# Opening of an eight-core streaming-encoder trunk: x in five pieces on one queue, block 0 in halves, six PSUM banks, and the sum of squares moved behind block 2

## The chip, the cores and the metric

The kernel runs on the 8 cores of one Trainium2 chip, as one program without talk between the cores. The metric is the device time of the slowest core in microseconds (us). Each core computes the 64 output tokens of one chunk; cores differ only in their inputs.

## The reference

The reference is a two-layer trunk in float32 over 512 tokens of width 1024:

```python
def rmsnorm(x, g):
    xf = x.astype(jnp.float32)
    y = xf * lax.rsqrt(jnp.mean(xf * xf, axis=-1, keepdims=True) + EPS)
    return (y * g.astype(jnp.float32)).astype(x.dtype)

def swiglu(x, w_gu, w_down):
    g, u = jnp.split(x @ w_gu, 2, axis=-1)
    return (jax.nn.silu(g) * u) @ w_down

for layer in range(DEPTH):
    h = h + 0.5 * swiglu(rmsnorm(h, ffn_norm[layer, 0]), ffn_w_gu[layer, 0], ffn_w_down[layer, 0])
    ...  # layer 0: RG-LRU block; layer 1: sliding-window attention
    h = h + 0.5 * swiglu(rmsnorm(h, ffn_norm[layer, 1]), ffn_w_gu[layer, 1], ffn_w_down[layer, 1])
    ...  # after layer 0: keys and values for layer 1
return rmsnorm(h, final_norm)
```

The change touches only the first `rmsnorm` and `swiglu` of layer 0. The feed-forward width is 2816.

## The kernel before

Each core needs its chunk and what comes ahead of it, so the first feed-forward block and part of the recurrence are computed for all 512 token columns (zero-padded in front); later stages work on 128 or 64 tokens. The state `h` lies as 8 tiles of 128 features by 512 tokens.

**The weights** come as one stream of blocks of [128, 1024] float32 (512 KB), in the order in which TensorE uses them. The SP queue loads all of them (L490), each into the place that was freed first, and waits for the user of what lay there before. For the first feed-forward block, a weight block n is then split in two: ScalarE rounds it to `w_hi` (L540), and VectorE or GpSimd subtracts to give the rest `w_lo` (L436). There are four slots for split blocks (`RING`). `rest_on_pool` names the blocks whose rest GpSimd makes: from block 4 on. Here blocks 0 to 3 are VectorE's.

**x times the norm's gain** is split in the same way: ScalarE makes `hg_hi` (L543, `gain_head`), VectorE `hg_lo` (L886, `gain_rest`). The factor 1/rms isn't in it; it is multiplied in when a PSUM bank is drained.

**A block on TensorE** (`ring_group`, L1355 on) is 8 k-tiles of three matmuls: `w_hi` by `hg_hi`, `w_hi` by `hg_lo`, `w_lo` by `hg_hi` (L1350, L1351, L1352), 24 matmuls of 512 columns into one bank. Blocks take turns over four banks (`BANKS`), so block 4 needs the drain of block 0.

**The first norm.** ScalarE squares the 8 tiles of x (L549, two buffers), VectorE adds them up (L882), TensorE sums over the partitions with one matmul by ones (L1364, `sum_prefix_squares`, after block 1), ScalarE takes the root (L553), VectorE inverts it (L892). Only then can VectorE drain block 0 and block 1 (L898). A pair of drains, the SiLU on ScalarE (L583), the product (L956), and its split (L587, L959) make one tile of the activation. Six such pairs and eight down-blocks make the first of three cycles (`PARTS`).

**The order of the opening** is written out by hand, engine by engine. SP: x tile 0, block 0, x tiles 1, 3, 5, 7, blocks 1 onward. ScalarE's queue: parameters, x tiles 2, 4, 6, tables. ScalarE and VectorE: as in the rows of their order below.

Of the kernel before, what the change touches and what calls it, by code (L numbers as in the profile page):

```python
# [41 lines left out]
BANKS = 4  # L42
PARTS = ((0, 6), (6, 8), (14, 8))
# [49 lines left out]


# [43 lines left out]

def chunk_ends(f):

    return {FFN[f] + sum(CHUNK_BLOCKS[:c + 1]) - 1: c for c in range(N_CHUNKS)}
# [15 lines left out]
def rest_on_pool(b):  # L157

    return RING <= b < XB[2]
# [28 lines left out]
def trunk_program(nc, x, params, weights, tables, out):  # L188
    with ExitStack() as ctx:
# [137 lines left out]
        x_loaded = [sem(f"x_loaded{t}") for t in range(DT)]  # L327
# [4 lines left out]
        lru_const_exp = sem("lru_const_exp")  # L332
        w_rounded = sem("w_rounded")
# [136 lines left out]
        def _(sp):  # L470
# [22 lines left out]
            sp.dma_start(h[:, 0, :], x[:, 0, :]).then_inc(x_loaded[0], 16)  # L493
            load(0)
            for t in range(1, DT, 2):
                sp.dma_start(h[:, t, :], x[:, t, :]).then_inc(x_loaded[t], 16)
# [35 lines left out]
        def _(act):  # L532
# [27 lines left out]
            for t in range(2, DT, 2):  # L560
                act.dma_start(h[:, t, :], x[:, t, :]).then_inc(x_loaded[t], 16)
            act.dma_start(tab[:, :], tables).then_inc(tables_loaded, 16)
            act.wait_ge(params_loaded, 16)
            for o in range(DT):
                act.wait_ge(x_loaded[o], 16)
                gain_head(V_FFN, o)
                if o == 0:
                    round_weights(-RING)
            round_weights(1 - RING)
            for o in range(DT):  # L570
                square(0, o)
                if o in (3, 7):
                    round_weights(2 + o // 4 - RING)
            act.wait_ge(consts_set, 2)
# [3 lines left out]
            for part, (first, tiles) in enumerate(PARTS):  # L578
                for t in range(tiles):
# [4 lines left out]
                    round_weights(b)  # L584
                    round_weights(b + 1)
# [287 lines left out]
        def _(dve):  # L873
# [21 lines left out]
            def drain_scaled(dst, b, g):  # L895

                dve.wait_ge(w_used, b + 1)
                nc.vector.tensor_tensor(dst, bank[g % BANKS][:, :], rstd[:, :], ALU.mult).then_inc(drained, 1)  # L898
# [37 lines left out]
            for o in range(DT):  # L936
                gain_rest(0, V_FFN, o)
                if o == 0:
                    split_weights(-RING)
# [8 lines left out]
            for part, (first, tiles) in enumerate(PARTS):  # L948
# [17 lines left out]
                for o in range(DT):  # L966
                    b = DOWN1[part] + o
                    dve.wait_ge(w_used, b + 1)
                    nc.vector.scalar_tensor_tensor(h[:, o, :], bank[b % BANKS][:, :], 0.5, h[:, o, :], ALU.mult,  # L969
# [368 lines left out]
        def _(pe):  # L1338
# [16 lines left out]
            def ring_group(b, k_tiles, x_hi, x_lo, ready):  # L1355

                if b >= BANKS:
                    pe.wait_ge(drained, b + 1 - BANKS)
                wait_rest(pe, b)
                group(weight_slot(b), bank[b % BANKS], k_tiles, x_hi, x_lo, ready, w_used)  # L1360

# [5 lines left out]

            pe.wait_ge(consts_set, 3)
            for part, (first, tiles) in enumerate(PARTS):
# [398 lines left out]
```

## Time and profile before

| | us |
|---|---|
| Median of 3 timed runs | 784.16 (784.01 to 784.17) |
| The profiled execution | 785.45 |
| Its span, slowest core (core 5) | 783.3 |
| Spans of the eight cores | 777.1 to 783.3 |
| TensorE matmuls busy | 743.5 (95%) |
| VectorE, ScalarE, GpSimd busy | 314.2, 259.0, 165.7 |
| HBM read | 164.96 MB |

The span runs from the first to the last instruction of a core; the time of an execution holds what lies around it as well. Times in the rows below are microseconds from the start of the core's span. PE is TensorE's matmuls, DVE is VectorE, ACT is ScalarE, POOL is GpSimd, SP is SyncE, which issues loads. What stands in square brackets in a row is the idle time of the engine ahead of it, and what ended it. The end of a matmul is modelled and overlaps the next, so the pace is read from start to start.

### The profile page before, as it was taken

Reading aid. Unit: us, or ns where it says so; the run is one execution under the profiler, and the core shown is the slowest. Engines: PE = TensorE matmul, PEld = TensorE weight load, DVE = VectorE, ACT = ScalarE, POOL = GpSimd, SP = SyncE. Lnnn points to the kernel's source line nnn. Section 1 sums busy time; section 2 is a strip of 40 time slices with the busy share of each in tenths; the row PEclk is TensorE's granted clock in tenths of the full one; section 3 lists DMA queues with packets and bytes.
Section 4 is the critical chain, followed back from the end, with each engine's and each line's share of the span. In section 5 each row is a group of like instructions: output and inputs, shape, how many; then the busy total and the mean of one; then the engine's idle time right before and its main releaser. Section 6 shows DMA issues by size and latency. Waiting matters only on the chain.

```text
span 783.3 us, 8041 instructions; the slowest of 8 cores (777.1 to 783.3 us)
## 1 busy us (share of the span) xinstructions
PE 743.5 (95%) x3170; PEld 502.7 (64%) x3170; DVE 314.2 (40%) x434; ACT 259.0 (33%) x347; POOL 165.7 (21%) x80
## 2 busy tenths in 40 slices
PE   3999999999999999999999998999999999999775
PEld 2788788888888888878766644788443344633221
DVE  3753214433311333343667768987013112221101
ACT  4642223323212232234337685786000002310001
POOL 0174453554443544444000000000000000000000
PEclk9999999999999999999999999999999999999998
DMA  8993333323323231011892699999999999999993
GB/s 240 328 323 113 114 110 106 108 82 106 102 87 108 84 105 30 25 55 54 232 343 96 187 336 300 289 325 333 330 344 317 341 315 344 325 332 340 316 342 98
DMA packets 47604, 165.74 MB, mean 212 GB/s; under 512 B 6224, under 2 KB 6352, under 8 KB 47568
## 3 DMA queue, kind: packets, MB, share of 16 engines
q1 hardware_dynamic: 46320, 163.99, 65.0%
q10 hardware_dynamic: 1248, 1.25, 0.6%
q8 instruction: 25, 0.41, 0.2%
q14 instruction: 11, 0.09, 0.0%
HBM read 164.96 MB, written 0.26 MB: 211 GB/s over the span
## 4 chain that ended last, share of the span: by engine, by line
PE 84%; DMA 9%; DVE 4%; ACT 1%; issue 1%; SPq 1%; DVEq 0%; ACTq 0%
PE bank L1350 16%; PE bank L1352 16%; PE bank L1351 16%; PE bank L1422 7%; PE bank L1397 7%; PE bank L1409 5%; PE bank L1436 5%; DMA raw_early<-weights_dram 4%; PE bank L1466 3%; DMA h<-weights_dram 3%; PE bank L1440 2%; DMA raw_ring<-weights_dram 2%; PE bank L1514 1%; PE bank L1515 1%; PE bank L1481 1%
## 5 line engine op out<-in xcount | busy, mean ns | idle before, releaser
L1350 PE MATMUL bank<-hg_hi,w_hi 128*128 128x512 f32 x416 | 164.7, 396 | 12.7 <-DVE w_lo L436 12.7
L1352 PE MATMUL bank<-hg_hi,w_lo 128*128 128x512 f32 x416 | 162.6, 391 | 0.0
L1351 PE MATMUL bank<-hg_lo,w_hi 128*128 128x512 f32 x416 | 162.6, 391 | 0.0
L436 POOL TENSOR_TENSOR w_lo<-raw_early,w_hi 128x1024 fp32r<-128x1024 f32 x30 | 75.0, 2506 | 109.3 <-ACT w_hi L540 109.2
L1350 PEld LDWEIGHTS bank<-hg_hi,w_hi 128*128 128x128 f32 x416 | 78.6, 189 | 30.0 <-issue 13.3
L1351 PEld LDWEIGHTS bank<-hg_lo,w_hi 128*128 128x128 f32 x416 | 78.6, 189 | 17.2 <-issue 1.0
L1352 PEld LDWEIGHTS bank<-hg_hi,w_lo 128*128 128x128 f32 x416 | 78.5, 189 | 16.6
L436 POOL TENSOR_TENSOR w_lo<-raw_first,w_hi 128x1024 fp32r<-128x1024 f32 (+1 forms) x27 | 62.8, 2327 | 77.6 <-ACT w_hi L540 77.6
L898 DVE TENSOR_TENSOR tmp<-bank,norms 128x512 f32<-128x512 f32 x44 | 30.2, 691 | 118.3 <-PE bank L1352 118.2
L1350 PE MATMUL bank<-act_hi,w_hi 128*128 128x512 f32 x176 | 68.7, 390 | 1.3 <-DVE act_lo L959 1.3
L1352 PE MATMUL bank<-act_hi,w_lo 128*128 128x512 f32 x176 | 68.5, 389 | 0.0
L1351 PE MATMUL bank<-act_lo,w_hi 128*128 128x512 f32 x176 | 68.5, 389 | 0.0
L513 POOL TENSOR_TENSOR rs<-mean_sq,minus_half 128x1 f32<-128x1 f32 x6 | 4.2, 702 | 266.0 <-DVE mean_sq L1181 253.8
L540 ACT ACTIVATE w_hi<-raw_early 128x1024 fp32r<-128x1024 f32 x37 | 38.6, 1052 | 60.7 <-PE bank L1352 55.1
L540 ACT ACTIVATE w_hi<-raw_first 128x1024 fp32r<-128x1024 f32 (+1 forms) x29 | 28.9, 996 | 69.0 <-PE bank L1352 69.0
L969 DVE SCALAR_TENSOR_TENSOR h<-bank,h 128x512 f32<-128x512 f32 x24 | 16.6, 692 | 85.4 <-PE bank L1352 85.4
L959 DVE TENSOR_TENSOR act_lo<-tmp,act_hi 128x512 fp32r<-128x512 f32 x22 | 42.8, 1945 | 17.4 <-ACT act_hi L587 17.4
L583 ACT ACTIVATE tmp<-tmp 128x512 f32<-128x512 f32 x22 | 13.9, 632 | 86.0 <-DVE tmp L898 86.0
L1436 PE MATMUL bank<-rounded_view 128*128 128x512 f32 (+1 forms) x120 | 39.2, 377 | 0.0
L1350 PEld LDWEIGHTS bank<-act_hi,w_hi 128*128 128x128 f32 x176 | 33.0, 188 | 8.9 <-DVE act_lo L959 2.1
L1352 PEld LDWEIGHTS bank<-act_hi,w_lo 128*128 128x128 f32 x176 | 33.0, 188 | 6.9
L1351 PEld LDWEIGHTS bank<-act_lo,w_hi 128*128 128x128 f32 x176 | 33.0, 188 | 6.8
(252 smaller groups left out, 962.0 us busy)
## 6 DMA issues: line engine op xcount, KB each, us to landing
raw_early<-weights_dram SPq DMA_DIRECT2D x93, 512.0 KB, 13.1
raw_act<-weights_dram SPq DMA_DIRECT2D x48, 512.0 KB, 13.7
raw_ring<-weights_dram SPq DMA_DIRECT2D x46, 512.0 KB, 15.2
raw_hg<-weights_dram SPq DMA_DIRECT2D x40, 512.0 KB, 11.1
raw_more<-weights_dram SPq DMA_DIRECT2D x30, 512.0 KB, 15.9
h<-weights_dram SPq DMA_DIRECT2D x24, 512.0 KB, 19.0
raw_first<-weights_dram SPq DMA_DIRECT2D x22, 512.0 KB, 3.8
raw_first<-weights_dram SPq DMA_DIRECT2D x8, 384.0 KB, 19.1
```

Of the source, the lines that this page charges most:

```text
L436: unit.tensor_tensor(lo[:, cols], raw(b)[:, cols], hi[:, cols].bitcast(F32), ALU.subtract).then_inc(done, 1)
L540: nc.scalar.activation(weight_slot(n)[0][:, cols], raw(n)[:, cols], ACT.Copy).then_inc(w_rounded, 1)
L898: nc.vector.tensor_tensor(dst, bank[g % BANKS][:, :], rstd[:, :], ALU.mult).then_inc(drained, 1)
L959: nc.vector.tensor_tensor(actv_lo[:, t, :], tmp[:, 3, :], actv_hi[:, t, :].bitcast(F32), ALU.subtract).then_inc(act_split, 1)
L1350: nc.tensor.matmul(dst, hi, x_hi[:, k, :], start=(k == 0), stop=False)
L1351: nc.tensor.matmul(dst, hi, x_lo[:, k, :], start=False, stop=False)
L1352: mm = nc.tensor.matmul(dst, lo, x_hi[:, k, :], start=False, stop=(k == k_tiles - 1))
L1397: mm = nc.tensor.matmul(dst[n * CHUNK:(n + 1) * CHUNK, 0:cols], x[:, k, :], raw(b)[:, at:at + cols], start=(k == 0), stop=(k == DT - 1))
L1409: mm = nc.tensor.matmul(dst[n * CHUNK:(n + 1) * CHUNK, :], x[:, k0 + n, :], raw(b)[:, n * HALF:(n + 1) * HALF], start=(k0 == 0), stop=(k0 ...
L1422: mm = nc.tensor.matmul(dst[:, 0:cols], x[:, k, :], raw(b)[:, at:at + cols], start=(k == 0), stop=(k == k_tiles - 1))
L1436: nc.tensor.matmul(dst[:, 0:cols], band_x_hi[:, k, :], w[:, at:at + cols], start=(k == 0 and i == 0), stop=False)
L1466: mm = nc.tensor.matmul(gate_bank(hb, n)[:, :], raw(GATE[hb])[:, at:at + P], lru_x[:, (2 * hb + k) % 4, :], start=(k == 0), stop=(k == 1))
```

## The change

Loads: x comes in five pieces (tiles 0, 1, 2 and 3, 4 and 5, 6 and 7), all on the SP queue, with the two halves of block 0 between them; the tables are loaded by ScalarE's queue after the rounding of block 1. Block 0 is rounded and subtracted in halves, the first after x tile 0, the second after x tile 3, and its first four k-tiles wait for the first half alone. TensorE starts with 26 matmuls of 128 columns on the constant `ones`, into bank 5. The first feed-forward block takes turns over six banks. The sum of squares stands behind block 2. The rests of blocks 2 and 3 are made by GpSimd. The roundings of blocks 4 and 5 stand ahead of the root on ScalarE.

```diff
 BANKS = 4
+FIRST_BANKS = 6
 PARTS = ((0, 6), (6, 8), (14, 8))
...
+WARM_MATMULS = 26
...
+X_PIECES = ((0, 1), (1, 2), (2, 4), (4, 6), (6, 8))
+X_PIECE = [n for n, (first, last) in enumerate(X_PIECES) for _ in range(first, last)]
...
 def rest_on_pool(b):
-    return RING <= b < XB[2]
+    return 2 <= b < XB[2]
...
         k_turned = sqsum[:, :].rearrange("p (v a t) -> p v a t", v=KV_HEADS, a=2)
-        x_loaded = [sem(f"x_loaded{t}") for t in range(DT)]
+        x_loaded = [sem(f"x_loaded{n}") for n in range(len(X_PIECES))]
...
-            sp.dma_start(h[:, 0, :], x[:, 0, :]).then_inc(x_loaded[0], 16)
-            load(0)
-            for t in range(1, DT, 2):
-                sp.dma_start(h[:, t, :], x[:, t, :]).then_inc(x_loaded[t], 16)
+            def load_x(n):
+                tiles = slice(*X_PIECES[n])
+                sp.dma_start(h[:, tiles, :], x[:, tiles, :]).then_inc(x_loaded[n], 16)
+            load_x(0)
+            sp.dma_start(raw(0)[:, 0:HALF], weights[0, :, 0:HALF]).then_inc(first_half_loaded, 16)
+            load_x(1)
+            load_x(2)
+            sp.dma_start(raw(0)[:, HALF:BLK], weights[0, :, HALF:BLK]).then_inc(raw_loaded[PLACE[0]], 16)
+            load_x(3)
+            load_x(4)
             for b in range(1, N_BLOCKS):
                 load(b)
...
             act.dma_start(vec[:, :], params).then_inc(params_loaded, 16)
             act.wait_ge(consts_set, 1)
             nc.scalar.activation(warm[:, :], ones[:, 0:1], ACT.Copy)
-            for t in range(2, DT, 2):
-                act.dma_start(h[:, t, :], x[:, t, :]).then_inc(x_loaded[t], 16)
-            act.dma_start(tab[:, :], tables).then_inc(tables_loaded, 16)
             act.wait_ge(params_loaded, 16)
             for o in range(DT):
-                act.wait_ge(x_loaded[o], 16)
+                act.wait_ge(x_loaded[X_PIECE[o]], 16)
                 gain_head(V_FFN, o)
                 if o == 0:
-                    round_weights(-RING)
+                    act.wait_ge(first_half_loaded, 16)
+                    nc.scalar.activation(weight_slot(0)[0][:, 0:HALF], raw(0)[:, 0:HALF],
+                                         ACT.Copy).then_inc(first_half_rounded, 1)
+                if o == 3:
+                    act.wait_ge(raw_loaded[PLACE[0]], 16)
+                    nc.scalar.activation(weight_slot(0)[0][:, HALF:BLK], raw(0)[:, HALF:BLK],
+                                         ACT.Copy).then_inc(w_rounded, 1)
             round_weights(1 - RING)
+            act.dma_start(tab[:, :], tables).then_inc(tables_loaded, 16)
             for o in range(DT):
                 square(0, o)
                 if o in (3, 7):
                     round_weights(2 + o // 4 - RING)
+            round_weights(0)
+            round_weights(1)
             act.wait_ge(consts_set, 2)
             root(0)
...
                     n = first + t
                     act.wait_ge(drained, b + 1)
                     nc.scalar.activation(tmp[:, 1, :], tmp[:, 0, :], ACT.Silu).then_inc(silu_done, 1)
-                    round_weights(b)
-                    round_weights(b + 1)
+                    if b:
+                        round_weights(b)
+                        round_weights(b + 1)
                     act.wait_ge(act_product, n + 1)
                     nc.scalar.activation(actv_hi[:, t, :], tmp[:, 3, :], ACT.Copy).then_inc(act_rounded, 1)
                     if n == PARTS[0][1]:
...
             def drain_scaled(dst, b, g):
                 dve.wait_ge(w_used, b + 1)
-                nc.vector.tensor_tensor(dst, bank[g % BANKS][:, :], rstd[:, :], ALU.mult).then_inc(drained, 1)
+                nc.vector.tensor_tensor(dst, bank[g % FIRST_BANKS][:, :], rstd[:, :], ALU.mult).then_inc(drained, 1)
             lc_steps = [0]
...
             for o in range(DT):
                 gain_rest(0, V_FFN, o)
                 if o == 0:
-                    split_weights(-RING)
+                    dve.wait_ge(first_half_rounded, 1)
+                    hi, lo = (w[:, 0:HALF] for w in weight_slot(0))
+                    nc.vector.tensor_tensor(lo, raw(0)[:, 0:HALF], hi.bitcast(F32),
+                                            ALU.subtract).then_inc(first_half_split, 1)
+                if o == 3:
+                    dve.wait_ge(w_rounded, 1)
+                    hi, lo = (w[:, HALF:BLK] for w in weight_slot(0))
+                    nc.vector.tensor_tensor(lo, raw(0)[:, HALF:BLK], hi.bitcast(F32),
+                                            ALU.subtract).then_inc(w_rest_dve, 1)
             split_weights(1 - RING)
             for o in range(DT):
                 add_square(0, o)
...
                 for o in range(DT):
                     b = DOWN1[part] + o
                     dve.wait_ge(w_used, b + 1)
-                    nc.vector.scalar_tensor_tensor(h[:, o, :], bank[b % BANKS][:, :], 0.5, h[:, o, :], ALU.mult,
+                    nc.vector.scalar_tensor_tensor(h[:, o, :], bank[b % FIRST_BANKS][:, :], 0.5, h[:, o, :], ALU.mult,
                                                    ALU.add).then_inc(drained, 1)
                     if last and o:
                         add_square(1, o - 1)
...
             def ring_group(b, k_tiles, x_hi, x_lo, ready):
-                if b >= BANKS:
-                    pe.wait_ge(drained, b + 1 - BANKS)
-                wait_rest(pe, b)
-                group(weight_slot(b), bank[b % BANKS], k_tiles, x_hi, x_lo, ready, w_used)
+                if b >= FIRST_BANKS:
+                    pe.wait_ge(drained, b + 1 - FIRST_BANKS)
+                if b:
+                    wait_rest(pe, b)
+                group(weight_slot(b), bank[b % FIRST_BANKS], k_tiles, x_hi, x_lo, ready, w_used)
             def sum_prefix_squares(norm):
                 pe.wait_ge(sq_summed, 9 * (norm + 1))
...
                                  ).then_inc(rms_summed, 1)
+            def first_ready(k):
+                pe.wait_ge(hg_split, k + 1)
+                if k == 0:
+                    pe.wait_ge(first_half_split, 1)
+                if k == DT // 2:
+                    wait_rest(pe, 0)
             pe.wait_ge(consts_set, 3)
+            for _ in range(WARM_MATMULS):
+                nc.tensor.matmul(bank[5][:, 0:P], ones[:, :], ones[:, :], start=True, stop=True)
             for part, (first, tiles) in enumerate(PARTS):
                 for n in range(2 * tiles):
                     b = GU1[part] + n
-                    ring_group(b, DT, hgv_hi, hgv_lo, lambda k: pe.wait_ge(hg_split, k + 1))
-                    if b == 1:
+                    ring_group(b, DT, hgv_hi, hgv_lo, (lambda k: pe.wait_ge(hg_split, k + 1)) if b else first_ready)
+                    if b == 2:
                         sum_prefix_squares(0)
                 for o in range(DT):
                     b = DOWN1[part] + o
```

On ScalarE, at the start, the order is before:

```order
L543 ACTIVATE hg_hi<-h,vec 128x512
L540 ACTIVATE w_hi<-raw_early 128x1024
L543 ACTIVATE hg_hi<-h,vec 128x512 x7
L540 ACTIVATE w_hi<-raw_early 128x1024
L549 ACTIVATE sq<-h 128x512 x4
L540 ACTIVATE w_hi<-raw_early 128x1024
L549 ACTIVATE sq<-h 128x512 x4
L540 ACTIVATE w_hi<-raw_early 128x1024
L553 ACT_TABLE_LOAD
```

and after (L562 is `gain_head`, L585 and L589 the halves of block 0, L559 the rounding of the other blocks, L568 the square, L572 the root):

```order
L562 ACTIVATE hg_hi<-h,vec 128x512
L585 ACTIVATE w_hi<-raw_early 128x512
L562 ACTIVATE hg_hi<-h,vec 128x512 x3
L589 ACTIVATE w_hi<-raw_early 128x512
L562 ACTIVATE hg_hi<-h,vec 128x512 x4
L559 ACTIVATE w_hi<-raw_early 128x1024
L592 DMA tab<-tables_dram 128x520
L568 ACTIVATE sq<-h 128x512 x4
L559 ACTIVATE w_hi<-raw_early 128x1024
L568 ACTIVATE sq<-h 128x512 x4
L559 ACTIVATE w_hi<-raw_early 128x1024 x3
L572 ACT_TABLE_LOAD
```

Block 0's rounding is in two parts, the tables' load moved behind block 1's rounding, and blocks 3, 4 and 5 are rounded in a row ahead of the root.

On VectorE, from the split of x up to the first drains, before:

```order
L886 SCALAR_TENSOR_TENSOR hg_lo<-h,vec,hg_hi 128x512 x7
L436 TENSOR_TENSOR w_lo<-raw_early,w_hi 128x1024
L882 TENSOR_TENSOR norms<-norms,sq 128x512 x4
L436 TENSOR_TENSOR w_lo<-raw_early,w_hi 128x1024
L882 TENSOR_TENSOR norms<-norms,sq 128x512 x4
L436 TENSOR_TENSOR w_lo<-raw_early,w_hi 128x1024
L892 RECIPROCAL norms<-norms 128x512
```

and after:

```order
L972 TENSOR_TENSOR w_lo<-raw_early,w_hi 128x512
L912 SCALAR_TENSOR_TENSOR hg_lo<-h,vec,hg_hi 128x512 x4
L448 TENSOR_TENSOR w_lo<-raw_early,w_hi 128x1024
L908 TENSOR_TENSOR norms<-norms,sq 128x512 x8
L918 RECIPROCAL norms<-norms 128x512
```

The two subtractions among the additions are gone; GpSimd has seven of them in a row at its start instead of five.

On TensorE, around the sum of squares, before:

```order
L1352 MATMUL bank1<-hg_hi,w_lo 128x512
L1364 MATMUL bank7<-norms,ones 128x512
L1350 MATMUL bank2<-hg_hi,w_hi 128x512
L1351 MATMUL bank2<-hg_lo,w_hi 128x512
L1352 MATMUL bank2<-hg_hi,w_lo 128x512
```

and after:

```order
L1386 MATMUL bank2<-hg_hi,w_lo 128x512
L1399 MATMUL bank7<-norms,ones 128x512
L1384 MATMUL bank3<-hg_hi,w_hi 128x512
L1385 MATMUL bank3<-hg_lo,w_hi 128x512
L1386 MATMUL bank3<-hg_hi,w_lo 128x512
```

The sum stands one block later. The numbers in bank7 and bank3 are PSUM banks.

## Rows read from the trace of the kernel before

**Rows 1.** Busy time by stretch, core 5 (start:end, length, busy per engine, clock, DMA).

```profile
34.06:384.17 350.11, 348.84 (x1538) 288.13 (x1537) 124.78 (x159) 106.55 (x131) 160.50 (x66) 1.00 0.35 108
420.00:430.00 10.00, 10.00 (x38) 6.87 (x37) 8.45 (x11) 5.49 (x7) 0.00 (x0) 1.00 0.00 0
500.00:600.00 100.00, 100.00 (x401) 62.58 (x400) 49.64 (x51) 40.18 (x46) 1.59 (x3) 1.00 1.00 328
```

**Rows 2.** Spans and granted clock of two cores.

```profile
core 2: 777.6 us, clock 0.996
...
core 5: 783.3 us, clock 0.994
```

**Rows 3.** Timeline of core 2: first drain, second sum (start, us, engine line).

```profile
31.89 1.29 DVE L898 TENSOR_TENSOR tmp<-bank,norms 128x512 f32<-128x512 f32 x2
...
381.78 1.02 PE L1364 MATMUL bank<-norms,ones 128*128 128x512 f32 x2
```

**Rows 4.** Timeline of core 5: two pairs of drains, second sum.

```profile
34.25 1.29 DVE L898 TENSOR_TENSOR tmp<-bank,norms 128x512 f32<-128x512 f32 x2
...
39.61 1.28 DVE L898 TENSOR_TENSOR tmp<-bank,norms 128x512 f32<-128x512 f32 x2
...
384.17 1.02 PE L1364 MATMUL bank<-norms,ones 128*128 128x512 f32 x2
```

**Rows 5.** DMA queues in 0:10, then 10:20; q1 is SP's, q10 ScalarE's.

```profile
q1 hardware_dynamic: 497, 1.18, 47.2%
q10 hardware_dynamic: 444, 0.63, 27.5%
...
q1 hardware_dynamic: 883, 2.56, 83.3%
q10 hardware_dynamic: 276, 0.49, 17.6%
```

**Rows 6.** Timelines of ScalarE and then VectorE, core 5, opening.

```profile
2.63 1.12 ACTq L562 DMA_DIRECT2D tab<-tables_dram  x1
...
15.26 1.95 ACT L543 ACTIVATE hg_hi<-h,vec 128x512 fp32r<-128x512 f32 x3 [1.14 <-DMA h<-x_dram]
18.00 1.06 ACT L540 ACTIVATE w_hi<-raw_early 128x1024 fp32r<-128x1024 f32 x1 [0.79 <-DMA raw_early<-weights_dram]
...
22.29 1.04 ACT L540 ACTIVATE w_hi<-raw_early 128x1024 fp32r<-128x1024 f32 x1
...
19.10 1.23 DVE L436 TENSOR_TENSOR w_lo<-raw_early,w_hi 128x1024 fp32r<-128x1024 f32 x1 [1.00 <-ACT w_hi L540]
20.24 3.07 DVE L882 TENSOR_TENSOR norms<-norms,sq 128x512 f32<-128x512 f32 x4
```

**Rows 7.** Timeline of TensorE, core 5: block 1, the sum, block 2.

```profile
20.38 0.50 PE L1350 MATMUL bank<-hg_hi,w_hi 128*128 128x512 f32 x1 [0.28 <-DVE w_lo L436]
...
25.73 0.39 PE L1352 MATMUL bank<-hg_hi,w_lo 128*128 128x512 f32 x1
27.64 1.12 PE L1364 MATMUL bank<-norms,ones 128*128 128x512 f32 x2 [1.52 <-DVE norms L882]
...
28.83 0.39 PE L1351 MATMUL bank<-hg_lo,w_hi 128*128 128x512 f32 x1
```

**Rows 8.** Timeline of TensorE, core 3: start of block 1.

```profile
21.33 0.50 PE L1350 MATMUL bank<-hg_hi,w_hi 128*128 128x512 f32 x1 [2.28 <-DVE w_lo L436]
...
22.05 0.63 PE L1352 MATMUL bank<-hg_hi,w_lo 128*128 128x512 f32 x1
22.48 0.63 PE L1350 MATMUL bank<-hg_hi,w_hi 128*128 128x512 f32 x1
...
25.04 0.43 PE L1350 MATMUL bank<-hg_hi,w_hi 128*128 128x512 f32 x1
```

**Rows 9.** One tile's and one line's instructions, whole run, ns min/median/max.

```profile
L436 POOL TENSOR_TENSOR w_lo<-raw_early,w_hi x30: 2420/2425/2883, 36.7 to 371.0; 128x1024 fp32r<-128x1024 f32 x30
...
L956 DVE TENSOR_TENSOR tmp<-tmp x22: 691/692/2946, 35.6 to 335.4; 128x512 f32<-128x512 f32 x22
```

More of the change, by code:

```diff
@@ L332, in trunk_program @@
         lru_const_exp = sem("lru_const_exp")
+        first_half_loaded = sem("first_half_loaded")
+        first_half_rounded = sem("first_half_rounded")
+        first_half_split = sem("first_half_split")
         w_rounded = sem("w_rounded")
```

## The prediction, made before the change was run

> **What bounds the kernel now.** I read the busy time by stage first [rows 1]. The reader is to see three stages. From 34 to 384 us, the feed-forward cycles over all 512 tokens, TensorE is busy 348.8 of 350.1 us and DMA has spare time. Then DMA goes quiet while buffers are still held (420 to 430 us: 0 GB/s), and from 440 us to the end it is full (500 to 600 us: share 1.00, 328 GB/s). The second look is at two cores [rows 2 to 4], because the eight cores start unequally and so try out what an earlier start is worth. Core 2 drains its first bank at 31.89 us, core 5 at 34.25; core 2 reaches the second sum of squares (L1364) at 381.78, core 5 at 384.17. That is 349.89 and 349.92 us: what is won ahead of the first drain is still there at 384 us. Behind it lie 395.8 and 399.1 us, a stage whose loads are issued as the earlier stages release buffers, so it moves with them. The third look is at the opening itself, the only place that the edit touches: loads [rows 5], ScalarE and VectorE [rows 6], TensorE [rows 7].
>
> In the opening, block 1 is late, not block 0. Its load has landed at 18.00, when ScalarE starts to round it (1.06); VectorE subtracts (19.10 to 20.33); TensorE starts at 20.38, 0.28 us after it had finished block 0 [rows 6, 7]. Block 1 keeps TensorE to 25.96 (last matmul 25.73 plus a spacing of 0.23). Then it idles to 27.64 for the sum of squares, 1.68 us, and the sum's matmul holds it to 28.60 (28.83 less 0.23), 0.96 us. I call the landing of block 1 W.
>
> **The loads.** In W what counts is how many bytes lie ahead of block 1's end. Before: x and blocks 0 and 1 are 2.10 + 0.52 + 0.52 MB, and the ACT queue carries parameters and tables, 0.07 + 0.27, beside them: 3.48 MB. After, the tables are issued behind the rounding of block 1: 3.22 MB. From 10 to 20 us both queues moved 2.56 + 0.49 MB, 305 GB/s [rows 5], so 0.27 MB are 0.9 us: W goes from 18.0 to about 17.1. One bound is the SP queue doing no better alone than it did beside the other (below, +3.1 us). The other is that longer runs for six of the eight x tiles let the opening go at 305 GB/s throughout, where the first 10 us moved only 1.81 MB: 3.22 MB would then pass some 3.5 us earlier than now. I take 0.9, which needs no new rate.
>
> **Halves, warm-up and piecewise x.** Block 0 can start once x tile 0 and a half block are there, but block 1 starts at W + 2.38 whatever block 0 does. The last x piece lies 0.52 MB ahead of W, 1.7 us at 305 GB/s, so at 15.4. Two gains at 0.65 (1.95 for three) and a VectorE pass of about as much bring it to 17.4, three matmuls to 18.1, against block 1's start at 19.5. So an earlier start of block 0 is worth nothing by itself: it takes the place of the former 0.28 us of idle with more idle. The 26 warm matmuls have 128 columns; the sum's matmul of the same type has 512 and took 0.96 [rows 7], so a quarter, 0.24, at full clock and 0.48 at half: 6.2 to 12.5 us, with half clock for the first four some 8 us, to about 9. Even the long end leaves 5.5 us of block 0 done by 18. Cost 0, hidden by W.
>
> **The sum of squares behind block 2.** This is where the time is. TensorE goes from block 1 straight to block 2: the idle 1.68 goes, the 0.96 stays but lies behind block 2. What is late next is the rest of block 2, now on GpSimd. ScalarE rounds it at 22.29 to 23.33 [rows 6]; 0.15 for the hand-over; GpSimd takes 2.42 to 2.88 where VectorE took 1.23 [rows 9]: ready at 25.90 to 26.36, against 25.96. The table's DMA issue now stands on ScalarE ahead of the squares. It took 1.12 before [rows 6]; VectorE's first addition waits only to 20.24, and two squares are then ready unless the issue lasts over 0.7 us, so up to 0.4 more. The wait is 0 to 0.8, and I take 0.2. Net 1.68 - 0.2 = 1.5 us.
>
> One row speaks against the new neighbour: VectorE's multiply of two SBUF tiles takes 0.69 as a rule and 2.95 once [rows 9], beside a subtraction on GpSimd. Additions 4 to 7 are such an operation and now run beside block 2's rest. The Trainium skill ("GPSIMD Engine Reference", Specifications) says that GpSimd shares its SBUF interface with VectorE and that VectorE instructions with two SBUF inputs are the ones that suffer. By the uncontended row the last addition ends near 27; by rule and long row near 29. Either is before 31.6, when the matmul asks for it, so the sum stays. Block 3's rest, rounded behind square 7, moves from about 31 to 32.1 in the same way, and block 3 starts at 26.16 + 5.46 + 0.96 = 32.6: thin, but free.
>
> **Six banks.** The first drain came 6.61 us after the sum's matmul began (27.64 to 34.25). The matmul now begins at 31.6 by the old W, so the first drain is at 38.2, ends at 38.9, and block 4 starts at 38.05. With four banks block 4 would wait 0.85 us; with six the first to need a freed bank is block 6, at 49.0. Its weights are the next in line: ScalarE rounds them behind the second SiLU. The first pair's drains came 5.36 us before the second's (34.25, 39.61 [rows 4]), with two roundings in between that now precede the root, so the second pair is drained from 43.6 or earlier, block 6 is rounded by 45.9 and subtracted by 48.7. It is on time, with 0.3 us or, without those roundings, about 2. Cost 0.
>
> **Sum.** 0.9 + 1.5 = 2.4 us. The profiled execution ran 785.45 us (span 783.3 and 2.2 around it), so 783.05; it stands 1.3 above the median of 784.16. The same 2.4 off the median gives **781.8 us**.
>
> **Rivals.**
> - The clock falls in block 0. On core 3 a pause of 2.28 us ahead of block 1 was followed by matmuls 0.43 apart (22.05 to 22.48) instead of 0.23: 1.2 instead of 2.4 GHz, by nine spacings 1.7 us in all [rows 8]. There the wait for the sum hid it; now nothing does but the 0.2 of block 2's wait. The gain would be 2.4 - 1.5 = 0.9: 783.3. For it: block 0 now starts earlier and pauses several times for x. Against it: by the arrivals above no pause passes 1.5 us, and core 5 had a pause of 1.68 and came back with 0.23. The Trainium skill ("TensorE: Matmul & The Clock Gate", What's actually happening) has idle time lower the clock and activity release it; core 3's rows agree.
> - One queue is slower than two. The SP queue carried 1.18 MB in its first 10 us and 2.56 in the next [rows 5]. If it does no better alone, its 3.15 MB up to block 1 pass at 10 + 1.97/0.256 = 17.7 us, where the 2.36 MB before passed at 14.6 and landed at 18.0. W would be 3.1 later, the result 1.6 slower: 785.8. It decides from the point where W is 1.5 us late. Against it: from 10 us on, while the ACT queue ran dry, the SP queue rose and took the whole rate. The Trainium skill ("DMA: Bandwidth & Descriptors", Queues, rings and completion order) lets each DMA engine take turns between the queues with work, so that one queue alone would have all of it. No run here yet shows that for the first 10 us.
> - The last stage eats it. DMA is full from 440 us on, and core 5's 399.1 against core 2's 395.8 us shows that it isn't rigid; if it ended by a shared limit of the memory, the gain would be 0: 784.2. Against it: its bytes wait for buffers, shown by 420 to 430 us at 0 GB/s.
> - The opening goes at 305 GB/s: the gain is 2.4 + 2.6 = 5: 779.2.
>
> **How the numbers follow.** Forecast 0.56, with its own range 780.6 to 782.8; clock 0.14; last stage 0.12; slower queue 0.10; fast opening 0.08. The range leaves out the far ends of the last two: 779.9 to 785.1. A change under 0.2%, 1.6 us, can't be told from none here. Faster: 0.53 of the forecast and 0.08, 0.61. Slower: 0.07 of the queue. Same: the rest, 0.32.
>
> **What would show it.** In the profile after: block 1's rounding starts at 16 to 17.5 on core 5; TensorE has no idle of over 0.5 us between block 1 and block 2; L1399 stands behind block 2; the first drain is later than before by about 3 us and the second sum of squares (the end of the first feed-forward part) is earlier by 2.4; the additions beside GpSimd take over 0.69. I am wrong if block 1's rounding starts later than 18, if block 1's matmuls are 0.43 apart, if TensorE waits on GpSimd for blocks 2, 3 or 6, or if 384 us becomes 382 and the end stays.

## The result, and the profile after

The changed kernel takes 779.93 us (median of 4 runs, 779.32 to 780.24); the kernel before takes 784.10 (784.01 to 784.17). The ratio is 0.9944, 95% interval 0.9933 to 0.9956: 4.2 us or 0.56% faster. The forecast was 2.4 us faster, 781.8. The direction was right, but the forecast size was little more than half of what came: 779.93 lies below the forecast's own 780.6 to 782.8 and at the very edge of the whole range, 779.9 to 785.1.

A later comparison of the same two kernels on another chip gave 780.07 against 784.20, ratio 0.9953 (0.9941 to 0.9966). So the gain is 3.7 to 4.4 us.

The spans of the changed kernel's cores, to be held against [rows 2]:

```profile
core: us from the first to the last instruction, mean granted TensorE clock
core 0: 778.0 us, clock 0.996
core 1: 776.1 us, clock 0.998
core 2: 777.1 us, clock 0.994
core 3: 777.8 us, clock 0.994
core 4: 777.6 us, clock 0.994
core 5: 776.2 us, clock 0.997
core 6: 775.7 us, clock 0.997
core 7: 775.8 us, clock 0.998
```

The cores have drawn together: 2.3 us between the shortest and the longest, where before it was 6.2 (777.1 to 783.3).

ScalarE of the changed kernel, core 5, which answers to [rows 6], then VectorE of the same core from 30 us on, which answers to [rows 4], then TensorE, which answers to [rows 7]. The columns are start, duration, engine and line; in brackets idle time and what ended it:

```profile
16.24 0.34 ACTq L592 DMA_DIRECT2D tab<-tables_dram  x1
16.28 1.04 ACT L559 ACTIVATE w_hi<-raw_early 128x1024 fp32r<-128x1024 f32 x1
...
20.55 1.05 ACT L559 ACTIVATE w_hi<-raw_early 128x1024 fp32r<-128x1024 f32 x1
...
26.09 2.94 ACT L559 ACTIVATE w_hi<-raw_early 128x1024 fp32r<-128x1024 f32 x3
...
36.33 1.29 DVE L924 TENSOR_TENSOR tmp<-bank,norms 128x512 f32<-128x512 f32 x2
...
39.72 1.28 DVE L924 TENSOR_TENSOR tmp<-bank,norms 128x512 f32<-128x512 f32 x2
...
16.60 0.50 PE L1384 MATMUL bank<-hg_hi,w_hi 128*128 128x512 f32 x1 [1.08 <-DVE hg_lo L912]
...
18.64 0.50 PE L1384 MATMUL bank<-hg_hi,w_hi 128*128 128x512 f32 x1 [0.36 <-DVE w_lo L448]
...
29.82 1.02 PE L1399 MATMUL bank<-norms,ones 128*128 128x512 f32 x2
...
379.63 1.02 PE L1399 MATMUL bank<-norms,ones 128*128 128x512 f32 x2
```

Block 1's rounding starts at 16.28 (was 18.00), block 1 on TensorE at 18.64 (20.38). Block 2 and the sum follow with no bracket: the 1.52 us in which TensorE waited for the sum of squares are gone. The first drain is 2.1 us later than before (36.33 against 34.25; the prediction had about 3), the second sum of squares 4.5 us earlier (379.63 against 384.17).

The same milestones over all cores, each a mean of eight with the lowest and highest. W is the start of block 1's rounding, the second sum is L1364 before and L1399 after, the tail is the span less the start of the second sum:

| | W | second sum | second sum less W | tail |
|---|---|---|---|---|
| before | 17.29 (15.6 to 19.0) | 383.46 | 366.15 to 366.18 | 396.8 |
| after | 15.82 (15.2 to 16.3) | 379.22 | 363.35 to 363.47 | 397.6 |

The third column is the useful one: it is the same on every core within 0.12 us, so differences of a tenth can be read from it, where whole times scatter by a microsecond. The second sum came 4.24 us earlier: 1.47 from W and 2.77 from the distance. The forecast had 0.9 and 1.5. So the distance holds 1.2 us or so that no term of the forecast names.

It stands near the end of the stage. This is VectorE of core 0 in the kernel before, at the end of the third cycle (22nd pair of blocks), and GpSimd and TensorE at the same place:

```profile
332.33 0.69 DVE L898 TENSOR_TENSOR tmp<-bank,norms 128x512 f32<-128x512 f32 x1 [4.75 <-PE bank L1352]
333.50 2.96 DVE L956 TENSOR_TENSOR tmp<-tmp 128x512 f32<-128x512 f32 x1 [0.47 <-DVE tmp L898]
337.15 0.69 DVE L959 TENSOR_TENSOR act_lo<-tmp,act_hi 128x512 fp32r<-128x512 f32 x1 [0.70 <-ACT act_hi L587]
...
333.47 2.44 POOL L436 TENSOR_TENSOR w_lo<-raw_early,w_hi 128x1024 fp32r<-128x1024 f32 x1 [1.79 <-ACT w_hi L540]
...
336.67 0.39 PE L1352 MATMUL bank<-act_hi,w_lo 128*128 128x512 f32 x1
337.90 0.50 PE L1350 MATMUL bank<-act_hi,w_hi 128*128 128x512 f32 x1 [0.84 <-DVE act_lo L959]
```

And the same place in the changed kernel, VectorE and then GpSimd:

```profile
330.73 0.69 DVE L924 TENSOR_TENSOR tmp<-bank,norms 128x512 f32<-128x512 f32 x1 [4.75 <-PE bank L1386]
331.53 0.69 DVE L990 TENSOR_TENSOR tmp<-tmp 128x512 f32<-128x512 f32 x1
332.92 2.16 DVE L993 TENSOR_TENSOR act_lo<-tmp,act_hi 128x512 fp32r<-128x512 f32 x1 [0.70 <-ACT act_hi L613]
...
331.87 2.66 POOL L448 TENSOR_TENSOR w_lo<-raw_early,w_hi 128x1024 fp32r<-128x1024 f32 x1 [1.79 <-ACT w_hi L559]
```

The long product of [rows 9] isn't a curiosity at the side. The last down projection waits for what comes behind it, so it stands on TensorE's path. Before, the product started 1.17 us after the drain's start, 0.03 after GpSimd's subtraction began, and took 2.96. After, it started 0.80 behind the drain, 0.34 ahead of GpSimd, and took 0.69; GpSimd's subtraction now stretches `act_lo` instead, which ends 4.35 us behind the drain's start instead of 5.51. TensorE's step of 1.23 us (336.67 to 337.90, a spacing being 0.23) has gone. GpSimd's subtraction starts 1.14 us behind the drain in both kernels, so it is VectorE's own start that moved, by 0.37 us, in code that the change does not touch. The rule quoted in the prediction (the Trainium skill, "GPSIMD Engine Reference", Specifications: VectorE instructions with two SBUF inputs suffer beside GpSimd) agrees with the product's 2.96 us and with the 2.16 us of `act_lo`. The product that starts first overlaps GpSimd for its last 0.35 us and keeps its 0.69; GpSimd then takes 2.66 instead of 2.44.

### The profile page after: what moved, and what is told of

Same layout as the page of the kernel before. It is cut to its first block, busy times and chain, and to the rows that moved or that the text cites. A ratio compares the mean times of both kernels' runs of the same rounds, so it can differ in the third digit from the quotient of the medians.

```text
span 778.0 us, 8146 instructions; the slowest of 8 cores (775.7 to 778.0 us)
## 1 busy us (share of the span) xinstructions
PE 749.6 (96%) x3222; PEld 508.7 (65%) x3222; DVE 312.7 (40%) x433; ACT 259.0 (33%) x348; POOL 170.5 (22%) x82
## 4 chain that ended last, share of the span: by engine, by line
PE 86%; DMA 9%; DVE 3%; ACT 1%; issue 1%; SPq 1%; DVEq 0%; ACTq 0%
PE bank L1384 17%; PE bank L1385 17%; PE bank L1386 17%; PE bank L1466 7%; PE bank L1441 7%; DMA raw_early<-weights_dram 6%; PE bank L1453 5%; PE bank L1480 5%; PE bank L1510 3%; DMA h<-weights_dram 3%; PE bank L1484 2%; PE bank L1558 1%; PE bank L1559 1%; PE bank L1525 1%; SPq L507 0%
## 5 line engine op out<-in xcount | busy, mean ns | idle before, releaser
L448 POOL TENSOR_TENSOR w_lo<-raw_early,w_hi 128x1024 fp32r<-128x1024 f32 x32 | 79.6, 2494 | 103.2 <-ACT w_hi L559 103.2
L1386 PEld LDWEIGHTS bank<-hg_hi,w_lo 128*128 128x128 f32 x416 | 78.1, 188 | 16.3
L559 ACT ACTIVATE w_hi<-raw_early 128x1024 fp32r<-128x1024 f32 x36 | 37.5, 1051 | 55.6 <-PE bank L1386 55.1
L559 ACT ACTIVATE w_hi<-raw_first 128x1024 fp32r<-128x1024 f32 (+1 forms) x29 | 28.9, 996 | 69.0 <-PE bank L1386 69.0
L993 DVE TENSOR_TENSOR act_lo<-tmp,act_hi 128x512 fp32r<-128x512 f32 x22 | 43.0, 1953 | 17.2 <-ACT act_hi L613 17.2
L608 ACT ACTIVATE tmp<-tmp 128x512 f32<-128x512 f32 x22 | 13.9, 633 | 83.4 <-DVE tmp L924 83.4
```

Source lines behind the costliest of these rows:

```text
L448: unit.tensor_tensor(lo[:, cols], raw(b)[:, cols], hi[:, cols].bitcast(F32), ALU.subtract).then_inc(done, 1)
L559: nc.scalar.activation(weight_slot(n)[0][:, cols], raw(n)[:, cols], ACT.Copy).then_inc(w_rounded, 1)
L993: nc.vector.tensor_tensor(actv_lo[:, t, :], tmp[:, 3, :], actv_hi[:, t, :].bitcast(F32), ALU.subtract).then_inc(act_split, 1)
L1386: mm = nc.tensor.matmul(dst, lo, x_hi[:, k, :], start=False, stop=(k == k_tiles - 1))
```

## Experiments

The first group asks where the 0.37 us comes from. The change puts other instructions ahead of this one on VectorE: the rest of block 0 is now two halves, the rests of blocks 2 and 3 are gone, so one fewer in all (433 instructions instead of 434). If the delay hangs on the place of an instruction in VectorE's stream, one short instruction more or less must move it.

**One tiny instruction more in the changed kernel**

```diff
+            nc.vector.memset(mean_sq[:, 7:8], 0.0)    # start of VectorE's stream
```

> After the change, with one more VectorE instruction at its start (a memset of one unused column, which nothing waits for). In the profile before, VectorE's product of the 22nd pair (L956) started 0.37 us late and then took 2.95 us beside a subtraction on GpSimd; TensorE lost 1.1 us. After, that product starts in time and takes 0.69. Theory A: the lateness hangs on the position of the instruction in VectorE's stream (a fetch of its code at that point; the change took one VectorE instruction away ahead of it). Then one instruction more brings the late product back: it takes over 2.9 us, the second sum of squares comes 1.1 us later relative to the rounding of block 1 (364.5 to 364.6 instead of 363.4 us), and the time is about 781.0. Theory B: it hangs on six banks or on where drains stand against GpSimd's subtractions. Then nothing changes: 363.4 and 779.9.

**The same in the kernel before**

> The kernel before, with the same one more VectorE instruction. Theory A: the late start moves to the instruction ahead of the product, a drain that waits 4.75 us for TensorE anyway; the product takes 0.69, the second sum of squares comes 365.0 us behind the rounding of block 1 instead of 366.17, and the time is 1.1 to 1.2 below the kernel before, 783.0. Theory B: nothing changes, 366.17 and 784.1.

VectorE of core 0, end of the third cycle, in the changed kernel with one instruction more:

```profile
330.29 0.69 DVE L924 TENSOR_TENSOR tmp<-bank,norms 128x512 f32<-128x512 f32 x1 [4.75 <-PE bank L1387]
331.45 2.96 DVE L991 TENSOR_TENSOR tmp<-tmp 128x512 f32<-128x512 f32 x1 [0.47 <-DVE tmp L924]
335.11 0.69 DVE L994 TENSOR_TENSOR act_lo<-tmp,act_hi 128x512 fp32r<-128x512 f32 x1 [0.70 <-ACT act_hi L613]
```

and in the kernel before with one more:

```profile
332.05 0.69 DVE L898 TENSOR_TENSOR tmp<-bank,norms 128x512 f32<-128x512 f32 x1 [4.75 <-PE bank L1353]
332.84 0.69 DVE L957 TENSOR_TENSOR tmp<-tmp 128x512 f32<-128x512 f32 x1
334.24 2.15 DVE L960 TENSOR_TENSOR act_lo<-tmp,act_hi 128x512 fp32r<-128x512 f32 x1 [0.70 <-ACT act_hi L587]
```

The two kernels have exchanged their rows. In the changed kernel the distance went to 364.46 to 364.61 (from 363.35 to 363.47), in the kernel before to 364.98 to 365.12 (from 366.15 to 366.18). The times: 783.96 against 786.77 for before on that chip, ratio 0.9960 (0.9945 to 0.9975), and 785.51, ratio 0.9985 (0.9975 to 0.9995). So a memset of one column makes the kernel before 1.2 us faster. That the place in the stream decides is shown, and the traces of all fourteen kernels agree. The profile counts 151 VectorE instructions ahead of this product in the five kernels in which it is late and long: the kernel before, the three below that change only its loads or its order, and the changed kernel with one more. In the nine others, the changed kernel and its other variants and the kernel before with one more, it counts 150, 152 or 153, and the product takes 0.69.

Why an instruction at such a place is late is not shown. An 8 KB transfer on the instruction queue q14 moves with the place too: on core 0 it starts at 334.2 us in the kernel before and at 323.2 with one instruction more. That would fit a fetch of code. But it starts 0.7 us behind the start of the late product, and in the changed kernel 1.1 us behind a product that is in time (332.6), so it is not a transfer that the product waited for, and no run here separates the causes.

**The loads alone**: x in pieces, one queue and the late tables, block 0 still whole and behind x tile 0, in the kernel before

> The kernel before with the new order of loads alone: x in pieces of 1, 1, 2, 2, 2 tiles on the SP queue, block 0 whole behind x tile 0, tables behind the rounding of block 1; all else as before. Theory 1 (fewer bytes ahead of block 1, 0.27 MB): rounding of block 1 starts 0.9 us earlier on each core, spread over cores as before (15.6 to 19.0), time 783.2. Theory 2 (one queue keeps the DMA engines together, less lag between them): the start is 1.5 earlier in the mean, 2.7 earlier on the latest core (at most 16.3 us), the cores lie within about 1 us, and the time is 782.2 to 782.6.

786.16, ratio 0.9988 (0.9978 to 0.9998): 0.9 us. W was 15.41 to 16.45 (mean 15.87), the distance 366.15 to 366.20. So W came 1.4 us earlier in the mean and lies within 1.04 us over the cores, and the distance did not move. That is the second theory's start, not the first's 0.9; how one queue brings it about is not shown. A good part of the gain didn't reach the end; I come back to that below.

**The order alone**: sum behind block 2, six banks, blocks 4 and 5 rounded ahead of the root, in the kernel before

```diff
-                    if b == 1:
+                    if b == 2:
                         sum_prefix_squares(0)
...
+            round_weights(0)
+            round_weights(1)
             act.wait_ge(consts_set, 2)
             root(0)
...
-                    round_weights(b)
-                    round_weights(b + 1)
+                    if b:
+                        round_weights(b)
+                        round_weights(b + 1)
```

> The kernel before with the order of the first cycles changed alone: the sum of squares follows block 2 instead of block 1, six PSUM banks, blocks 4 and 5 rounded ahead of the root instead of behind the first SiLU. Loads, block 0 and the rests stay as before, so VectorE's instructions keep their positions. Theory (order worth 1.6 us, the rest of the 2.8 is the late product at the end of the third cycle): from the rounding of block 1 to the second sum of squares 366.15 - 1.6 = 364.5 us, the product L956 still takes some 2.95 us at the 22nd pair, ratio near 0.998. Rival (the order removes all of the 2.8 us, and the product with it): 363.4, ratio near 0.9965.

781.15 against 782.90, ratio 0.9976 (0.9966 to 0.9986): 1.9 us. The distance was 364.35 to 364.45 on six cores (365.15 and 365.65 on two cores, where block 0, without warm matmuls ahead of it, ran at 1.2 GHz for most of its length and ended late), and the late product was in its place:

```profile
330.14 0.69 DVE L902 TENSOR_TENSOR tmp<-bank,norms 128x512 f32<-128x512 f32 x1 [4.75 <-PE bank L1356]
331.31 2.97 DVE L960 TENSOR_TENSOR tmp<-tmp 128x512 f32<-128x512 f32 x1 [0.47 <-DVE tmp L902]
```

The order is worth 1.77 us of distance and doesn't touch the product. The rival, 363.4, is out.

**The same order with blocks 4 and 5 rounded late**, behind the first SiLU as before

> As the run before it, but blocks 4 and 5 are rounded behind the first SiLU, where the kernel before had them. Theory (the early rounding is what lets the sum move back at all): TensorE ends block 3 some 20 us after the rounding of block 1 and waits for block 4's rest, which GpSimd starts only behind the first SiLU and a rounding, some 4.5 us; the distance from the rounding of block 1 to the second sum of squares is then about 369 us, ratio near 1.0035. Rival (GpSimd is early enough anyway, and the early rounding is not needed): distance under 366.2, ratio at or under 0.999.

788.84, ratio 1.0083 (1.0066 to 1.0099): 6 us slower than the kernel before, the distance 371.1 to 373.1. TensorE of core 0 at the start of block 4:

```profile
36.76 0.39 PE L1353 MATMUL bank<-hg_hi,w_lo 128*128 128x512 f32 x1
42.04 0.79 PE L1351 MATMUL bank<-hg_hi,w_hi 128*128 128x512 f32 x1 [4.90 <-POOL w_lo L437]
42.64 0.63 PE L1352 MATMUL bank<-hg_lo,w_hi 128*128 128x512 f32 x1
43.06 0.63 PE L1353 MATMUL bank<-hg_hi,w_lo 128*128 128x512 f32 x1
```

The theory's pause is there (4.90 us for GpSimd's rest, 4.5 expected), and a second cost that the expectation left out: behind the pause matmuls stand 0.42 apart, 1.2 GHz, on every core. The early roundings are what makes the later sum possible.

**The sum back behind block 1**, in the changed kernel

> After the change, with the sum of squares behind block 1 again. GpSimd makes the rest of block 2 beside the additions, which end at 26.94 on core 0 (rounding of block 1 at 16.07), while block 1 ends at about 24.03. Theory: TensorE idles about 2.9 us for the sum, so the second sum of squares comes 366.3 us behind the rounding of block 1 instead of 363.4, and the time is 782.8, 2.9 above after. Rival: the earlier root and drains give something back later; then less than 2 us are lost.

786.96, ratio 1.0004 (0.9993 to 1.0015): the changed kernel's whole gain is lost, where 2.9 us were expected. TensorE of core 0:

```profile
23.54 0.39 PE L1386 MATMUL bank<-hg_hi,w_lo 128*128 128x512 f32 x1
26.71 1.13 PE L1399 MATMUL bank<-norms,ones 128*128 128x512 f32 x2 [2.79 <-DVE norms L908]
27.27 0.99 PE L1384 MATMUL bank<-hg_hi,w_hi 128*128 128x512 f32 x1
28.07 0.63 PE L1385 MATMUL bank<-hg_lo,w_hi 128*128 128x512 f32 x1
28.49 0.63 PE L1386 MATMUL bank<-hg_hi,w_lo 128*128 128x512 f32 x1
28.92 0.63 PE L1384 MATMUL bank<-hg_hi,w_hi 128*128 128x512 f32 x1
```

With the rest of block 2 on GpSimd, the additions run beside it and the sum's matmul starts 10.90 us behind W instead of 9.64, 1.3 us later (2.79 us of waiting instead of 1.52). Two cores have the expected 366.3. The other six fell to 1.2 GHz behind the pause, as core 0 here, and have 367.8 to 369.2. The parts of the change need each other: the rests may go to GpSimd only when the sum has gone back.

**Four banks**, in the changed kernel

```diff
-FIRST_BANKS = 6
+FIRST_BANKS = 4
```

> After the change, over four PSUM banks. On core 0 the first drain ended at 36.9 us and block 4 would start at 36.0, so TensorE waits 0.9 us for bank 0 and then goes on without another wait: distance from block 1's rounding to the second sum 364.3 instead of 363.4. If the pause shifts the drains' meeting with GpSimd elsewhere, more. Time 0.9 above after, ratio 0.9955. Rival: the banks are worth nothing, 363.4.

781.21, ratio 0.9959 (0.9945 to 0.9972), not to be told from the changed kernel by the time; the distance can tell them apart, 364.43 to 364.54, 1.07 more. TensorE of core 0 waits 0.77 us for the first drain; the prediction had worked out 0.85:

```profile
36.77 0.50 PE L1384 MATMUL bank<-hg_hi,w_hi 128*128 128x512 f32 x1 [0.77 <-DVE tmp L924]
```

**The rests of blocks 2 and 3 back on VectorE**, in the changed kernel

```diff
-    return 2 <= b < XB[2]
+    return RING <= b < XB[2]
```

> After the change, with the rests of blocks 2 and 3 on VectorE again, where they took 1.23 instead of 2.45 us. Block 2's rest is ready 1.2 us earlier, but block 1 ends only at 7.96 us behind its rounding, so at most 0.07 us of wait go; the additions end later, at 9.6 us behind the rounding, while the sum's matmul asks at 13.6. Theory: distance 363.3 to 363.4, ratio 0.9944: that the rests moved is worth nothing. Two more VectorE instructions ahead put the late fetch two instructions forward, on a drain that waits anyway. Rival: the additions are late for the sum, distance over 364.

781.53, ratio 0.9955 (0.9936 to 0.9973); distance 363.20 to 363.29, 0.15 less. This part of the change costs 0.15 us of distance instead of bringing anything, too little for the time to show: with it the sum's matmul starts 13.61 us after W on core 0, without it 13.41.

**Tables issued early, on the second queue**, in the changed kernel

> After the change, with the tables' load (0.27 MB) back at ScalarE's queue at the start, beside x; x stays on the SP queue. Theory 1 (bytes ahead of block 1): its rounding starts 0.9 us later than after (mean over cores 16.7 instead of 15.8), the second sum of squares likewise, and the distance between the two stays 363.4. Theory 2 (one queue keeps cores and DMA engines together): the mean is 16.7 and the spread over cores stays within 1.2 us. Rival: with a second queue busy the spread of before (15.6 to 19.0) comes back. The time is 0.3 to 0.9 us above after, a ratio to before of 0.9948 to 0.9956.

780.84, ratio 0.9955 (0.9940 to 0.9970). W was 15.54 to 17.00, mean 16.39, 0.57 later than in the changed kernel instead of the 0.9 expected, and the spread over the cores of before did not come back; the time does not tell them apart. On core 7 block 0 fell to 1.2 GHz behind a step of 2.53 us between two matmuls, ended late, and the distance there was 364.26.

**No warm matmuls**

> After the change, without the 26 warm matmuls. Block 0 is over 1.2 us ahead of block 1 with them. Theory (they are hidden and needless): block 0's first matmuls are 0.43 apart instead of 0.23, it ends up to 1 us later but still ahead of block 1, and the distance from block 1's rounding to the second sum of squares stays 363.4; time as after, ratio 0.9944. Rival (they keep the clock up through block 0's pauses): block 1's matmuls start 0.43 apart on some or all cores, the distance is 364.5 to 365.3 there, ratio 0.9955 to 0.9965.

780.46, ratio 0.9949 (0.9929 to 0.9969). Block 0 began with 0.43 between matmuls instead of 0.23, and the distance stayed 363.36 to 363.43 on six cores: the slower block 0 is hidden, as W comes later. On two cores it was not quite hidden (363.63 and 363.99); block 1 ran at 0.23 there too, but started late.

**The changed kernel again**

> The changed kernel itself, on the same chip and in the same rounds as the next run, so that the two can be compared. The ratio to before was 0.9944; if the parts found so far add up (product of the 22nd pair 1.2 us, order of sum and blocks 1.6, loads 0.9 to 1.5), it is 0.9945 to 0.9955 here too, the distance from block 1's rounding to the second sum of squares is 363.4 and the rounding starts between 15.2 and 16.5 us.

This is the repeat named at the start: 0.9953, distance 363.35 to 363.45, W 14.81 to 16.49.

**Blocks 0 and 1 interleaved**: the changed kernel with both blocks in halves, their k-tiles in turns, the rests of 2 and 3 on VectorE, block 6 rounded ahead of the root, the sum behind block 3

> A version that uses what the runs showed: after the change TensorE still idles about 5 us in all before block 1, because block 1 is loaded, rounded and split whole behind x. Here block 1 comes in halves as well, its first half ahead of x tile 2, TensorE takes k-tiles 0 and 1 of block 0, then of block 1, then 2 and 3 of each, then the rest of each; blocks 2 and 3 have their rests made by VectorE, block 2 ahead of the squares, the sum of squares stands behind block 3, and block 6 is rounded ahead of the root. Theory (TensorE's work in the opening is the bound once block 1 doesn't wait for its last byte): blocks 0 and 1 are 48 matmuls of 0.23 us, 10.9 us from about 9.4, with small waits done at 20.3 to 21.3 instead of 24.0, so the second sum of squares comes 2.7 to 3.7 us earlier than after (375.5 to 376.5 on the mean core) and the time is 2.5 to 3.5 below after (ratio to before 0.990 to 0.991). Rivals: the root is one block later, so block 6 waits for its rounding or for its bank: then 1 to 3 us are given back at 47 us. Or the last stage keeps part: then the second sum moves by 3 and the time by less than 2.

778.95, ratio 0.9941 (0.9928 to 0.9954), against 0.9953 for the changed kernel on the same chip: 1.1 us better by the medians, though the intervals overlap. The second sum of squares came at 377.6 in the mean, 1.4 us earlier than the changed kernel's 379.0 there; 2.7 to 3.7 were expected. Where it fell short can be seen in the loads: on core 0 TensorE has no idle from 12.5 us on, but until then it waits for x tiles 2 and 3 and the first half of block 1 (landed at 12.3 and 11.1 us); the last core comes free of such waits at 13.9. On core 3 a step of 2.44 us between two matmuls was followed, 1.5 us later, by matmuls 0.43 apart, and that core's second sum came 1.8 us late (379.16).

## Why the prediction fell short, point by point

- **What bounds the kernel.** It was right that what is won before the first drain arrives at 384 us. But "busy 348.8 of 350.1" was read as a stage with nothing left to win. It held 1.3 us of idle, and 1.0 of that was the one step of 1.23 us in front of a down projection.
- **The failed step** is the use of the long product in [rows 9]. The prediction took 2.95 us as a price that the additions might pay in the opening, and did not ask whether the product it belongs to is on TensorE's path, nor why only one of 22 is long. It is, and the change took its delay away by shifting positions, so the sum put at nothing a term of 1.1 us of distance (1.13 and 1.11 in the two exchanges) and 1.2 us of time (ratio 0.9985). The second sum of squares came 1.84 us earlier than forecast; beside this term, 0.57 of that is the loads' and 0.12 the order's.
- **The sum behind block 2.** Forecast 1.68 - 0.2 = 1.5. The order alone gave 1.77 us of distance and GpSimd's rests took 0.15 back, together 1.62: right, the 0.2 included. As time the order alone measured 1.9 (1.1 to 2.7).
- **The loads.** Forecast 0.9 for W. Mean W fell by 1.47; over four kernels with the old loads the mean is 17.2 and the latest core stands at 17.6 to 19.6, over eight with the new ones 15.85 and 16.1 to 16.8. The term was too small where it was defined, and fewer bytes are not all of it: the tables are all of the bytes that the prediction counted, and with them early again W was only 0.57 later. As time the loads alone measured 0.9 (0.2 to 1.7), so the number in the sum came out by luck: the prediction held that what W gains arrives in full. It did not; why is open. The tails of that run are 400.3 us in the mean against 398.9 in the run beside it that has the old loads, and the two other kernels with the new loads on that chip have 400.0 and 400.7, one profile each. That says where the gain goes, but not by what.
- **Halves, pieces, warm-up at 0.** Right as far as the time can tell: without the warm matmuls the ratio is 0.9949, with them 0.9944 and 0.9953, and two cores lose 0.2 and 0.6 us of distance. No run takes the halves of block 0 out of the changed kernel; the loads alone, with block 0 whole, have the same W (15.87 against 15.82). The tables' issue took 0.34 instead of the 1.12 that the wait allowed for.
- **Additions beside GpSimd.** On core 0 they ended at 26.94, 10.87 us behind W; the forecast 27 to 29 was 9 to 11 behind its W of 18.0. The four beside block 2's rest took 4.98 us, where the four ahead of them took 3.08, and the sum did not wait for them.
- **Six banks at 0, four at 0.85.** Right: 0.77 with four, no wait with six.
- **Rivals.** *One queue slower than two* is out. It moved 1.60 MB from 0 to 10 us and 3.38 from 10 to 20, against 1.81 and 3.05 for two queues [rows 5], and W came earlier. That is not 305 GB/s from the start either, so *fast opening* is out as well; that the time came near its 779.2 is chance. *The clock*: the reason against it was wrong, since block 0 did have longer pauses than 1.5 us (between two matmuls 2.24 us on core 5, 2.52 on core 7). No core of the changed kernel fell to 1.2 GHz behind them, but one core each did so in four of its variants, behind steps of 1.94 to 2.53 us; with the tables early that cost this core 0.8 us of distance. *Last stage eats it*: at most a part, in the loads' term.

The parts as time: loads 0.9, order 1.9, the product 1.2, together 4.0, beside 3.7 to 4.4 for the whole. Each has an interval of some 0.8 us on either side, so the sum agrees only within that; the distances are what separates the parts.

What the queue was doing in the first 10 us of the changed kernel, core 5 (packets, MB, share), and from 10 to 20 us, beside [rows 5]:

```profile
q1 hardware_dynamic: 705, 1.60, 73.3%
q10 hardware_dynamic: 144, 0.07, 2.8%
...
q1 hardware_dynamic: 939, 3.38, 103.1%
```

## What to carry to other kernels

Look at the one outlier among many equal instructions and ask whether someone waits for what follows it: its cost is a term of any change that moves instructions on that engine, and a one-column memset is a cheap test of it. Measure a staged kernel by the distance between two milestones on each core; here it resolved 0.1 us, where the whole time resolved 0.8. And before moving a sum or a wait back, list what the engine then reaches earlier (here block 4's rest and the fifth bank), since without that partner the same move costs 6 us.

## What the runs showed of the hardware

- A VectorE instruction can start 0.37 us late by its place in the instruction stream alone; one more or one fewer short instruction ahead moves the delay elsewhere. Here it struck this product in all five kernels with 151 VectorE instructions ahead of it and in none of the nine with 150, 152 or 153.
- A VectorE multiply that started 0.03 us behind a GpSimd subtraction took 2.96 us, past the end of the subtraction (0.69 alone); started 0.34 us ahead of it, 0.69, and GpSimd then took 2.66 instead of 2.44.
- With x on two load queues, W lay 1.8 to 3.8 us apart over the cores (four kernels), with x on one queue 0.9 to 1.7 (nine kernels, one of them with the tables on the second queue).
- TensorE's clock fell to 1.2 GHz behind a step of 5.3 us between two matmuls on all eight cores, and behind one of 3.16 to 3.19 us on six of eight. The two cores that were spared had the same step, 3.18 and 3.19 us, and the same full row of matmuls ahead of it.
- Shorter steps in block 0 of the changed kernel's variants, which come soon after the warm matmuls, could do it as well: steps of 1.94, 2.28, 2.44 and 2.53 us on one core each, in four kernels. Steps of 2.52, 2.58, 2.64 and once 3.19 us at the same place on other cores were followed by 0.23 again.
